# A fused attention and state-space layer: two more weight slots in dead SBUF, and attention scores as three products of rounded parts

### Which function is being tuned?

```python
h = _rms_norm(x, g_pre)
proj = jnp.einsum('bld,df->blf', h, w_in)
c_q, c_kv, k_rope, gate_mla, u_ssm, gate_ssm = jnp.split(proj, [512, 768, 832, 1856, 2880], axis=-1)
# _mla: q, k_nope, v from the normed latents; rotary parts of q and k
s = (jnp.einsum('bqhd,bkhd->bhqk', qn, k_nope)
     + jnp.einsum('bqhr,bkr->bhqk', qr, k_rope))
...
p = jax.nn.softmax(s, axis=-1)
mla_out = jnp.einsum('bhqk,bkhd->bqhd', p, v)
# _s5: complex diagonal state space per group of 16 channels, then
y = jax.nn.gelu(y)
val, gate = jnp.split(jnp.einsum('blc,cf->blf', y, w_glu), 2, axis=-1)
ssm_out = val * jax.nn.sigmoid(gate)
mixed = jnp.concatenate([mla_out * jax.nn.silu(gate_mla), ssm_out * jax.nn.silu(gate_ssm)], axis=-1)
out = jnp.einsum('blf,fd->bld', mixed, w_out)
return x + _rms_norm(out, g_post)
```

### Which lines change?

Two slots (beside_raw) are added in the SBUF of mats, which is last read before ckv0 is consumed; only units up to gate1 may use them. gate is split in two pairs, and gate0 is fetched ahead of ckv2. lat_kv, k_mul and k_rot move to other buffers. q_abs, qr_t, k_t and kr_t become fp32r, their remainders q_lo, qr_lo, k_lo and kr_lo are taken by VectorE, and the scores use three(). ScalarE now copies both halves of k_t. The transposes of the keys stand between the first two and the last two val units. The wait for gs_done moves to the first product that writes its bank.

```diff
@@ -67,12 +67,12 @@
 ORDER = (("u0", 1), ("u1", 1), ("q0", 2), ("u2", 1), ("q1", 2), ("u3", 1), ("gm0", 1), ("gm1", 1), ("gm2", 1),
          ("u4", 1), ("gm3", 1), ("gm4", 1), ("gm5", 1), ("u5", 1), ("gm6", 1), ("gm7", 1), ("gs0", 1), ("u6", 1),
          ("gs1", 1), ("gs2", 1), ("gs3", 1), ("u7", 1), ("gs4", 1), ("gs5", 1), ("gs6", 1), ("gs7", 1), ("ckv0", 1),
-         ("ckv1", 1), ("uq", 3), ("uk", 1), ("ckv2", 1), ("gate", 4), ("val", 4), ("osa", 4), ("osb0", 1),
+         ("ckv1", 1), ("uq", 3), ("uk", 1), ("ckv2", 1), ("gate0", 2), ("gate1", 2), ("val", 4), ("osa", 4), ("osb0", 1),
          ("osb1", 1), ("uv", 1), ("osb2", 1), ("osb3", 1), ("oma", 4), ("omb", 4))
 
 FETCH = ("u0", "u1", "u2", "q0", "u3", "q1", "u4", "gm0", "gm1", "gm2", "u5", "gm3", "gm4", "gm5", "u6", "gm6",
-         "gm7", "gs0", "u7", "gs1", "gs2", "gs3", "gs4", "gs5", "gs6", "gs7", "ckv0", "ckv1", "uq", "uk", "ckv2",
-         "gate", "val", "osa", "osb0", "osb1", "uv", "osb2", "osb3", "oma", "omb")
+         "gm7", "gs0", "u7", "gs1", "gs2", "gs3", "gs4", "gs5", "gs6", "gs7", "ckv0", "ckv1", "uq", "uk", "gate0",
+         "ckv2", "gate1", "val", "osa", "osb0", "osb1", "uv", "osb2", "osb3", "oma", "omb")
 FIRST, COUNT, UNITS = {}, dict(ORDER), 0
 for _e, _n in ORDER:
     FIRST[_e] = UNITS
...
@@ -88,10 +88,12 @@
 
 
 
+
 RING = 5
 HRING = 2
 MORE = 8
-SLOTS = RING + HRING + MORE
+BESIDE = 2
+SLOTS = RING + HRING + MORE + BESIDE
 RAW_SLOT, RAW_BEFORE, LOADS = {}, {}, {}
 LOAD = [FIRST[_e] + _i for _e in FETCH for _i in range(COUNT[_e])]
 
@@ -100,10 +102,12 @@
     free = {s: -1 for s in range(RING)}
     free[RING] = last("ckv2")
     free[RING + 1] = last("ckv1")
-    free.update({s: last("ckv2") for s in range(RING + HRING, SLOTS)})
+    free.update({s: last("ckv2") for s in range(RING + HRING, SLOTS - BESIDE)})
+    free.update({s: last("ckv0") for s in range(SLOTS - BESIDE, SLOTS)})
     loads = [0] * SLOTS
     for w in LOAD:
-        s = min((n for n in free if n < RING or w not in NTH), key=lambda n: (free[n], n))
+        s = min((n for n in free if n < RING or (w not in NTH and (n < SLOTS - BESIDE or w <= last("gate1")))),
+                key=lambda n: (free[n], n))
         RAW_SLOT[w], RAW_BEFORE[w] = s, free[s]
...
+        lat_kv = sb("lat_kv", [P, TT, KVR], at_h_own)
...
+        kr_lo = sb("kr_lo", [P, SEQ], at_fold8 + 2048, F32R)
+        qr_lo = sb("qr_lo", [P, 2, P], at_fold8 + 4096, F32R)
...
-        lat_kv = sb("lat_kv", [P, TT, KVR], at_mats)
+        beside_raw = sb("beside_raw", [P, BESIDE, UNIT], at_mats)
...
+        k_t = sb("k_t", [P, 2, SEQ], at_u2, F32R)
+        kr_t = sb("kr_t", [P, SEQ], at_u2 + 4096, F32R)
...
+        q_lo = sb("q_lo", [P, 2, HB * P], at_sall, F32R)
+        k_lo = sb("k_lo", [P, 2, SEQ], at_sall + 4096, F32R)
...
@@ -400,7 +410,9 @@
                 return w_raw[:, n]
             if n < RING + HRING:
                 return w_whole[:, n - RING]
-            return more_raw[:, n - RING - HRING]
+            if n < SLOTS - BESIDE:
+                return more_raw[:, n - RING - HRING]
+            return beside_raw[:, n - SLOTS + BESIDE]
 
         def lo(w):
             return w_lo[:, RAW_SLOT[w]]
@@ -675,11 +687,12 @@
             act.wait_ge(S.qrT_done, 1)
             act.activation(qr_t.rearrange("p j n -> p (j n)"), ps[:, 5, 0:2 * P], ACT.Copy).then_inc(S.qrT_evac, 1)
             ready(ACT.Sigmoid)
-            act.wait_ge(S.w_used, last("gate") + 1)
+            act.wait_ge(S.w_used, last("gate1") + 1)
             act.activation(sig[:, :], ps[:, 4], ACT.Sigmoid).then_inc(S.sig_done, 1)
             ready(ACT.Exp)
-            act.wait_ge(S.kT_done, 1)
-            act.activation(k_t[:, 0], ps[:, 0], ACT.Copy).then_inc(S.kT_act, 1)
+            for i in range(2):
+                act.wait_ge(S.kT_done, i + 1)
+                act.activation(k_t[:, i], ps[:, i], ACT.Copy).then_inc(S.kT_act, 1)
             act.wait_ge(S.kT_done, 3)
             act.activation(kr_t[:, :], ps[:, 2], ACT.Copy).then_inc(S.krT_evac, 1)
             act.wait_ge(S.ssmT_done, 1)
...
@@ -1119,6 +1132,11 @@
             skip(3)
 
 
+            for i, bank in enumerate((7, 4)):
+                v.wait_ge(S.qabs_act, i + 1)
+                v.tensor_tensor(q_lo[:, i], ps[:, bank], q_abs[:, i].bitcast(F32), ALU.subtract).then_inc(S.qabs_dve, 1)
+
+
             v.wait_ge(S.ck_sq, TT)
             v.wait_ge(S.cosk_done, 2)
             k1, k2 = ps[:, 0:TT, KVR:KVR + HALF], ps[:, 0:TT, KVR + HALF:CKR]
@@ -1132,15 +1150,22 @@
             link(v.reciprocal(kv_inv[:, :], kv_root[:, :]))
             v.tensor_tensor(kv_inv[:, :], kv_inv[:, :], inv_col[:, 0:TT], ALU.mult).then_inc(S.ck_inv, 1)
             v.wait_ge(S.ck_inv, 1)
+            v.wait_ge(S.qrT_evac, 1)
+            v.tensor_tensor(qr_lo.rearrange("p j n -> p (j n)"), ps[:, 5, 0:2 * P],
+                            qr_t.rearrange("p j n -> p (j n)").bitcast(F32), ALU.subtract).then_inc(S.qrT_dve, 1)
             for t in range(TT):
                 v.scalar_tensor_tensor(lat_kv[:, t], ps[:, t, 0:KVR], kv_inv[:, t:t + 1], g_kv, ALU.mult, ALU.mult
                                        ).then_inc(S.kvn_done, 1)
 
+            for i in range(2):
+                v.wait_ge(S.kT_act, i + 1)
+                v.tensor_tensor(k_lo[:, i], ps[:, i], k_t[:, i].bitcast(F32), ALU.subtract).then_inc(S.kT_dve, 1)
+            v.wait_ge(S.krT_evac, 1)
+            v.tensor_tensor(kr_lo[:, :], ps[:, 2], kr_t[:, :].bitcast(F32), ALU.subtract).then_inc(S.kT_dve, 1)
+
             v.wait_ge(S.sg_done, 1)
             v.wait_ge(S.w_used, last("val") + 1)
             v.tensor_tensor(glu_rows[:, :], ps[:, 6], sig[:, :], ALU.mult).then_inc(S.glu_done, 1)
-            v.wait_ge(S.kT_done, 2)
-            v.tensor_copy(k_t[:, 1], ps[:, 1]).then_inc(S.kT_dve, 1)
 
             for p in range(HB):
                 v.wait_ge(S.scores_done, HB if p >= 2 else p + 1)
...
@@ -1287,6 +1312,8 @@
 
                 for k in ks:
                     for t in range(TT):
+                        if k == 0 and t == TT - 1:
+                            pe.wait_ge(S.gs_done, 1)
                         mm = product(k, t)
                 if ks[-1] == k1 - 1:
                     mm.then_inc(S.w_used, 1)
@@ -1361,7 +1388,6 @@
             own_rows("gs", (7,))
             pe.wait_ge(S.u_done, 3 * BATCHES)
             pe.wait_ge(S.y_sum, 4)
-            pe.wait_ge(S.gs_done, 1)
 
             keys(0, range(0, 3))
             turn_weights(7)
@@ -1402,13 +1428,16 @@
 
 
             pe.wait_ge(S.gelu_done, 1)
-            pe.wait_ge(S.qabs_act, 2)
+            pe.wait_ge(S.qabs_dve, 2)
             for i in range(4):
-                rows(FIRST["gate"] + i, y_t, 2 * i, 4, 2, i == 0, i == 3)
+                rows(FIRST[f"gate{i // 2}"] + i % 2, y_t, 2 * i, 4, 2, i == 0, i == 3)
             pe.wait_ge(S.y_sum, BATCHES)
-            for i in range(4):
-                rows(FIRST["val"] + i, y_t, 2 * i, 6, 2, i == 0, i == 3)
-
+
+            def value(units):
+                for i in units:
+                    rows(FIRST["val"] + i, y_t, 2 * i, 6, 2, i == 0, i == 3)
+
+            value((0, 1))
 
             pe.wait_ge(S.kvn_done, TT)
             pe.wait_ge(S.krot_done, 2)
@@ -1419,24 +1448,24 @@
             for t in range(TT):
                 mm = pe.transpose(ps[:, 2, P * t:P * t + P], k_rot[:, t].rearrange("p d f -> p (d f)"), ident)
             mm.then_inc(S.kT_done, 1)
+            value((2, 3))
             pe.wait_ge(S.glu_done, 1)
-            pe.wait_ge(S.qabs_act, 2)
             for r in range(HB):
                 mm = pe.transpose(ps[:, 7, P * r:P * r + P], glu_rows[:, P * r:P * r + P], ident)
             mm.then_inc(S.ssmT_done, 1)
 
 
-            pe.wait_ge(S.qrT_evac, 1)
-            pe.wait_ge(S.kT_act, 1)
-            pe.wait_ge(S.kT_dve, 1)
-            pe.wait_ge(S.krT_evac, 1)
+            pe.wait_ge(S.qrT_dve, 1)
+            pe.wait_ge(S.kT_dve, 3)
             for j in range(2):
                 for r in range(2 * j, 2 * j + 2):
                     for i in range(2):
-                        pe.matmul(ps[:, r], q_abs[:, i, P * r:P * r + P], k_t[:, i], start=i == 0, stop=False)
+                        cols = slice(P * r, P * r + P)
+                        three(ps[:, r], q_abs[:, i, cols], q_lo[:, i, cols], k_t[:, i], k_lo[:, i], i == 0, False)
                 for h in range(2):
-                    pe.matmul(ps[:, 2 * j + h], qr_t[64 * h:64 * h + 64, j], kr_t[64 * h:64 * h + 64, :], start=False,
-                              stop=True).then_inc(S.scores_done, 1)
+                    half = slice(64 * h, 64 * h + 64)
+                    three(ps[:, 2 * j + h], qr_t[half, j], qr_lo[half, j], kr_t[half, :], kr_lo[half, :], False, True
+                          ).then_inc(S.scores_done, 1)
             pe.wait_ge(S.mix_s, 1)
             for i in range(4):
                 rows(FIRST["osa"] + i, mix, 8 + 2 * i, 4, 2, i == 0, False)
```

(15 more changed lines are left out.)

### What did one profiled run look like?

One profiled execution on the slowest core, in us unless ns is written; L12 is line 12 of the kernel. 1 busy time (PEld: TensorE's weight loads), 2 busy tenths in 40 slices (PEclk: granted clock), 3 DMA queues, 4 the chain that ended last, 5 costly groups with the idle time before them and its releaser, 6 DMA issues.

```text
span 286.7 us, 4788 instructions; the slowest of 8 cores (280.9 to 286.7 us)
## 1 busy us (share of the span) xinstructions
PE 269.8 (94%) x1658; PEld 173.3 (60%) x1658; DVE 157.8 (55%) x254; ACT 84.1 (29%) x139; POOL 122.8 (43%) x145
## 2 busy tenths in 40 slices
PE   7799999999799999999999989999998799999982
PEld 3466666778378487586585769986952343435321
DVE  1678729983206168299869799988421125203003
ACT  2879533035320131410120441203452014300001
POOL 3313787988887982939769791000001000000000
PEclk9999999999999999999999999999999999999998
DMA  4999979879999897995895879407999999999992
GB/s 79 314 328 290 351 256 325 254 190 258 338 295 346 220 341 233 303 325 177 212 382 127 244 265 365 153 2 216 279 375 304 325 337 342 339 344 334 351 343 88
DMA packets 21878, 78.49 MB, mean 274 GB/s; under 512 B 10080, under 2 KB 10080, under 8 KB 14688
## 3 DMA queue, kind: packets, MB, share of 16 engines
q1 hardware_dynamic: 21856, 78.21, 84.6%
HBM read 73.74 MB, written 4.46 MB: 273 GB/s over the span
## 4 chain that ended last, share of the span: by engine, by line
PE 62%; DMA 24%; SPq 7%; DVE 2%; issue 2%; ACT 1%; DVEq 0%; ACTq 0%
PE ps L1221 13%; DMA late<-in_late 11%; PE ps L1183 8%; PE ps L1185 8%; PE ps L1184 8%; DMA more_raw<-in_units 5%; SPq L435 5%; PE ps L1255 5%; DMA w_raw<-in_units 4%; DMA x_cols<-in_x_cols 4%; PE ps L1284 3%; PE ps L1286 3%; PE ps L1285 3%; PE ps L1436 3%; PE ps L1239 2%
## 5 line engine op out<-in xcount | busy, mean ns | idle before, releaser
L1183 PE MATMUL ps<-h_hi,w_hi 128*128 128x512 f32 x128 | 51.6, 403 | 2.3 <-DVE w_lo L868 1.5
L1185 PE MATMUL ps<-h_hi,w_lo 128*128 128x512 f32 x128 | 50.0, 391 | 0.0
L1184 PE MATMUL ps<-h_lo,w_hi 128*128 128x512 f32 x128 | 49.9, 390 | 0.0
L868 DVE TENSOR_TENSOR w_lo<-w_raw,w_hi 128x512 fp32r<-128x512 f32 (+3 forms) x20 | 28.0, 1413 | 31.6 <-ACT w_hi L537 31.2
L1221 PE MATMUL ps<-w_raw,h_own 128*64 128x512 f32 (+1 forms) x192 | 37.1, 526 | 2.0 <-DMA w_raw<-in_units 2.0
L1183 PEld LDWEIGHTS ps<-h_hi,w_hi 128*128 128x128 f32 x128 | 24.0, 188 | 14.4 <-issue 9.9
L808 POOL TENSOR_TENSOR cw<-bbar,powers 128x512 f32<-128x512 f32 x16 | 24.6, 1537 | 18.6 <-PE ps L1239 17.3
L1185 PEld LDWEIGHTS ps<-h_hi,w_lo 128*128 128x128 f32 x128 | 24.0, 188 | 5.2
L1184 PEld LDWEIGHTS ps<-h_lo,w_hi 128*128 128x128 f32 x128 | 24.1, 188 | 4.5
L811 POOL TENSOR_TENSOR cw<-cw,tmp 128x512 f32<-128x512 f32 x16 | 24.9, 1554 | 2.3
L1221 PEld LDWEIGHTS ps<-w_raw,h_own 128*64 128x64 f32 x192 | 12.9, 136 | 19.4 <-issue 17.4
(11 more groups left out here) (208 smaller groups left out, 412.9 us busy)
## 6 DMA issues: line engine op xcount, KB each, us to landing
w_raw<-in_units SPq DMA_DIRECT2D x40, 1024.0 KB, 12.2
more_raw<-in_units SPq DMA_DIRECT2D x11, 1024.0 KB, 27.4
w_whole<-in_units SPq DMA_DIRECT2D x4, 1024.0 KB, 22.9
u_scratch<-ev SPq DMA_DIRECT2D x8, 480.0 KB, 9.2
u<-u_scratch SPq DMA_DIRECT2D x8, 480.0 KB, 10.3
x_cols<-in_x_cols SPq DMA_DIRECT2D x7, 512.0 KB, 12.1
w_raw<-in_first SPq DMA_DIRECT2D x8, 256.0 KB, 9.7
w_raw<-in_units SPq DMA_DIRECT2D x2, 960.0 KB, 9.4
```

Of the source, the lines that this page charges most:

```text
L868: v.tensor_tensor(lo(w)[:, cols], raw(w)[:, cols], hi(w)[:, cols].bitcast(F32), ALU.subtract).then_inc(S.lo_done, 1)
L1183: pe.matmul(o, s_hi, m_hi, start=start, stop=False)
L1184: pe.matmul(o, s_hi, m_lo, start=False, stop=False)
L1185: return pe.matmul(o, s_lo, m_hi, start=False, stop=stop)
```

### How fast was the old version?

| | before |
|---|---|
| median of 3 runs | 290.0 us (288.31 to 290.06) |
| profiled execution | 288.55 us, span of its slowest core 286.7 us |
| spans of the 8 cores | 280.9 to 286.7 us |
| PE / PEld / DVE / ACT / POOL busy | 269.8 / 173.3 / 157.8 / 84.1 / 122.8 us |
| DMA | 78.49 MB, 84.6% of 16 engines' span |
| chain that ended last | PE 62%, DMA 24%, SPq 7%, DVE 2% |

### What happened to the run time?

The kernel now needs 1.4% less time.

The changed kernel takes 283.9 and 285.7 us, against 289.15 us (median of 4, 287.75 to 290.06 us) for the kernel before on the same chip: ratio 0.9859, 95% interval [0.9815, 0.9903], some 4 us or 1.4% less. (Two of its four runs took 304 and 320 us, with the cores of one die at a lower granted clock; the comparison leaves them out.) The profiled execution took 283.89 us, with a span of 282.1 us on core 7, the slowest, and 276.5 to 282.1 us over the eight cores.

The account below looks back on a forecast made before the run. From 195 us the weight stream bounds the kernel, TensorE close behind. Moving 6.2 us of transfers earlier and TensorE's 4.0 + 2.2 - 0.5 = 5.7 us take about 5.8 of 290.0 us: 284.2, stated as 284.0 us, range 281.5 to 286.6.

Parts of the forecast that it names:

- The main cause: Transfers resting ahead of 195 us: about 10.8 us unused; two gate0 units in slots free near 181 us fill 6.2 us.
- The direction and the time: Whole kernel: 284.0 us, range 281.5 to 286.6 us; chances faster by over 1% 0.87, within 1% 0.11, slower 0.02.
- The end of the stream and of TensorE: Landing of late, 281.2 us before, comes at about 275.0 us; TensorE's last product also at about 275.0 us.
- The waits for weights: TensorE's waits for weight data, 2.9 and 1.1 us, should vanish: 4.0 us.
- The cheaper scores: Products of rounded parts replace FP32 ones in the scores, 9.5 us before: 2.2 us less on TensorE.
- The GLU product left bare: Before its transposes TensorE waits about 0.9 us for the GLU product, against a 0.4 us wait removed: 0.5 us back.
- TensorE's wait for the gate's result (gs_done): The wait moved to the first product writing its bank; counted as nothing.
- The way to slower: gate0's slots open only near 192 us, ckv2 lands 6.2 us later, TensorE waits some 2 us: 292 us.

### Why was the prediction right, and which of its terms were off?

**The main cause.** The kernel was held by its stream of weights in the last third, and just ahead of it the stream had stood still for about 7 us on the slowest core (2 GB/s from 186 to 193 us), for want of a free slot. Two slots that are free 10 us earlier (the loads are issued at 181.3 us, the next ones at 191.5 us) let 2 MB more through in that hole. The runs isolate this: with the two slots and the new order of the loads, but without the rounded scores, the turn of the keys and the moved wait, the kernel took 285.4 us (ratio 0.9863 [0.981, 0.9915]), the same as with the whole change (0.9859 [0.9815, 0.9903]); with those three but without the slots and the order it took 289.2 us (1.0014 [0.9984, 1.0045]); and with the whole change, but the loads for the two slots queued behind that of the weight unit ckv2, which had to wait until ckv1 was consumed, 288.3 us (0.9984 [0.996, 1.0009]). So the slots alone do not do it: the in-order queue has to reach them while the hole lasts.

**The direction and the time.** The forecast was 284.0 us and 281.5 to 286.6 us, faster by over 1%; the runs of the comparison took 283.9 and 285.7 us. By the ratio the gain is 1.4%, some 4.1 us, and 5.8 us had been forecast, so the time came out closer than the gain: the kernel before took 289.15 us here, and the forecast had set out from 290.0 us and been lowered by 0.2 us more.

**The end of the stream and of TensorE.** Both were put at about 275.0 us. On core 0, for which the sum was made, the last load (late) landed at 274.5 us and TensorE's first product on o_sq, which follows the last weights, began at 274.9 us. On core 7, the slowest in this execution, it was 276.5 and 276.1 us. That the two lie so close is also right: one more megabyte in the stream made the kernel 1.5 us slower (286.3 us), about half of the 3.1 us that it takes to move.

**The waits for weights, put at 4.0 us: too small for that core.** From the transposes of q_rot to the first product on o_sq TensorE took 70.5 us on core 0 before (210.24 to 280.77 us), and 65.3 us on every core with the slots and the order alone, 5.2 us less. The idle time before an operation counts from the modelled end of the one before. In the trace a unit of weights is busy for 1.94 us, but the next follows 1.77 us after its start if nothing is waited for, so each of the four waits costs 0.17 us more than it shows, 0.7 us in all. The remaining 0.5 us is spread over the products: each of the four units behind a wait is busy 1.94 us where one that follows without a wait is busy 1.89 us, 0.2 us in all, and one group of five units ran 9.09 us where with the slots it runs 8.75 us, 0.3 us.

**The same term, too large for the chip.** The sum took core 0's waits, the largest of the eight. The mean over the cores of that stretch was 69.3 us before, so the slots are worth 4.0 us on average, and the whole change 4.7 us (64.6 us after). The spans agree: over the eight cores their mean fell from 283.7 to 279.3 us, by 4.4 us, and on core 0, for which the sum was made, from 286.7 to 280.9 us, by 5.8 us. The kernel ends with its slowest core, and in the profiled execution that is core 7, with a stretch of 66.3 us and 1.6 us of waits left. Waits that are left are not the only way to lose the difference, though: with the slots and the order alone no core waits, and the slowest still took 283.7 us, as its stretch began at 212.4 us, some 2 us behind that of core 0 before. What share each has in the 1.7 us between the forecast gain and the measured one is open.

**The cheaper scores, put at 2.2 us: 1.7 us, and only on TensorE.** From the first product of the scores to the first one behind them it was 9.35 us with float32 products and 7.68 us with three products of rounded parts each. The forecast's rate was right: 0.23 us for a product of rounded parts of 512 columns, for 0.24 us forecast, and 0.92 us for a float32 one. The Trainium skill's page FP8 and Floating Point Precision, section TensorE Precision Notes, says that a true float32 matmul makes four passes through the array; the trace agrees, as 0.92 is four times 0.23. Left out was what it costs to change between the latent products (128 rows) and the rotary ones (64 rows): the first product behind such a change takes 0.43 us in place of 0.23, and the chain shows three of them in the scores, 0.6 us. The 24 latent products and the 12 rotary ones, two at a time, are 30 times 0.23, 6.9 us, and the changes and the edges of the group make it 7.7 us. The Trainium skill's page TensorEngine Tiling (Array Packing), section Key Properties, says that changing the tiling mode drains TensorE; the 0.43 us are in line with it, but that a drain is what they are was not tested. In the time of the kernel the saving does not show: the kernel without it and the whole change are at ratios of 0.9863 and 0.9859, with intervals of half a per cent to each side. Without the slots it turned into waiting for weights, 2.7 to 6.0 us a core where it was 1.9 to 4.0 us.

**The GLU product left bare, put at 0.5 us net: 0.6 us.** The forecast had the remainders of the turned keys hidden behind two value units, and TensorE waiting for VectorE's GLU product instead. From the first transpose of the keys to the first score it was 2.37 us with float32 scores and the keys turned behind all of the value, and 2.97 us, less the two value units, with the whole change. With the rounded scores, turning the keys ahead of half of the value hides 0.5 us against turning them behind all of it (3.48 us, read where the granted clock was 1.00; that kernel's whole time was taken at a lower clock and isn't used). Scores and turn together: 65.28 to 64.26 us from the transposes of q_rot to the first product on o_sq, 1.0 us, where 2.2 - 0.5 = 1.7 us had been forecast.

**TensorE's wait for the gate's result (gs_done), moved to a later product and counted as nothing: right.** TensorE's waits on core 0 ahead of 200 us, before:

```profile
PE ps L1284 <- ACT gs_s L645: 1.0, 1, 1.0
```

and after:

```profile
PE ps L1264 <- POOL cw L824: 1.0, 1, 1.0
```

The wait of 1.0 us went, and the transposes that follow came to wait 1.0 us for GpSimd's product cw.

**The way to slower** was gate0, queued ahead of ckv2, finding its slots open only near 192 us, with 292 us for it. That condition did not occur: the loads of gate0 were issued at 178.0 to 182.4 us on the eight cores (181.3 us on the slowest), and ckv2's followed at 191.5 us on the slowest, as ckv1 was consumed. With gate0 behind ckv2 the kernel took 288.3 us: the gain goes, but nothing is lost. The forecast's case, with ckv2 behind a late gate0, was not tried.

### What carries over to other kernels?

A stream of loads that is the limit later on was helped here where it stood still. Look for the hole in the transfers' slices ahead of the bound stretch, find the slot and the place in the in-order queue that end it, and count the bytes that fit. Work taken off an engine that waits for such a stream turned into waiting; measure it over a stretch between two fixed instructions on every core, where 1 us shows that the kernel's time didn't resolve. And a sum made on the slowest core of one trace is a sum for the core with the most waits: take the mean of the cores as the lower end of the gain.

### What did the runs show of the hardware?

The two cores of each pair (0 and 1, 2 and 3, 4 and 5, 6 and 7) don't run level. In 31 executions (2 of the changed kernel, 4 with its slots alone, 10 with its scores alone, 10 with gate0 behind ckv2, 4 with one more megabyte, and the profiled one of before) the spans within a pair differ by 0.5 to 8.7 us, mostly by 3 to 7 us, and which core is ahead changes from execution to execution. In the changed kernel core 1 issues the loads that fill its hole at 178.0 us and core 0 at 182.4 us, each counted from the start of its own span; how far apart the two cores start, the trace doesn't say. Windows of core 1:

```profile
179.00:186.00 7.00, 7.00 (x50) 7.00 (x49) 6.23 (x14) 0.00 (x0) 0.00 (x0) 1.00 0.96 397
186.00:193.00 7.00, 7.00 (x46) 3.97 (x44) 6.38 (x9) 0.69 (x1) 0.00 (x0) 1.00 0.52 130
```

and of core 0:

```profile
179.00:186.00 7.00, 7.00 (x60) 6.84 (x57) 6.47 (x11) 2.08 (x3) 0.00 (x0) 1.00 0.27 82
186.00:193.00 7.00, 7.00 (x48) 6.50 (x49) 6.24 (x12) 0.00 (x0) 0.00 (x0) 1.00 0.90 369
```

Core 1 moves 397 GB/s in a window in which core 0 moves 82 GB/s, and 332 to 350 GB/s is what core 7 gets in the full slices from 212 to 268 us. The Trainium skill's page HBM Reference, section Specifications (TRN2), says that the two cores of a domain share its bandwidth, about 358 GB/s each with both streaming and about 425 GB/s for one alone; the rows are in line with it, at 397 beside 82 and at 332 to 350. That this sharing is what sets the lead of one core over the other was not tested.
